# Gate and up tiles as 64-row products in both row halves of the array, the lower half a tile and an eighth behind

### What does this kernel compute?

```python
D_MODEL = 1024; SEQ = 256; DEC_BATCH = 8; DEC_SEQ = 8; DEPTH = 2
D_FF = 2816

def _rmsnorm(x, w):
    xf = x.astype(F32)
    y = xf * lax.rsqrt(jnp.mean(xf * xf, axis=-1, keepdims=True) + NORM_EPS)
    return (y * w.astype(F32)).astype(x.dtype)

def _swiglu(x, w_gate, w_up, w_down):
    return (jax.nn.silu(x @ w_gate) * (x @ w_up)) @ w_down

def _trunk_layer(x, lp, st):
    x = x + 0.5 * _swiglu(_rmsnorm(x, lp['norm_ffn1']), lp['ffn1_gate'], lp['ffn1_up'], lp['ffn1_down'])
    h = _rmsnorm(x, lp['norm_mix'])
    ...
    x = x + mixed @ lp['w_out']
    x = x + 0.5 * _swiglu(_rmsnorm(x, lp['norm_ffn2']), lp['ffn2_gate'], lp['ffn2_up'], lp['ffn2_down'])
    ...
```

### Which lines change?

A product of 128 input features is cut into two of 64, one in each row half of the array. The upper half (partitions 0 to 63) of a tile is made with all its eight blocks first, and the lower half (64 to 127) is added to the same bank later, nine blocks behind (LAG = KT + 1). Products of the two halves alternate in TensorE's queue, each on another bank. At the start of each SwiGLU's loop the upper half runs alone for nine blocks, and at its end the lower half does. The lower half of a tile waits for `upper_done`; the weight slot and the bank are given free at the end of the lower half. Three signals of the mixing block become three stages of one, which frees two semaphores.

```diff
+PAIRED, LAG = 2 * FT - RING, KT + 1
...
-    "rw_P": 1, "kk_rn": 1, "rb": 1, "rw_ops": 1, "kPi": 1, "bPi": 1, "bonus": 1,
+    "rw_P": 1, "kk_rn": 1, "rb": 1, "rw_keyed": ("bPi", "rw_ops", "kPi"), "bonus": 1,
...
+        upper_done = signal("upper_done", 2 * PAIRED)
...
-                def gate_up(i, m):
-                    tile_mm(layer, base + 2 * m, 2 * m, i)
-                    tile_mm(layer, base + 2 * m + 1, 2 * m + 1, i)
+                def half_rows(b, q, k, j):
+
+                    w, v = ((wh, xh), (wh, xl), (wl, xh))[j]
+                    return pe.matmul(ps[:, q, 0:TOK], w[half[b], slot(layer, base + q), k * 128:(k + 1) * 128], v[half[b], k, :],
+                                     start=b == 0 and k == 0 and j == 0, stop=b == 1 and k == KT - 1 and j == 2)
+
+                def upper(q, k, j, i):
+
+                    if k == 0 and j == 0:
+                        pe.wait_ge(lo_ready.sem, layer * UNITS + i * RING + base + q + 1)
+                        if q % 2 == 0:
+                            pe.wait_ge(gu_read.sem, layer * 2 * FT + f * FT + i * 2 + q // 2 - 1)
+                    ins = half_rows(0, q, k, j)
+                    if k == KT - 1 and j == 2:
+                        ins.then_inc(upper_done.sem, 1)
+
+                def lower(q, k, j, i):
+
+                    if k == 0 and j == 0:
+                        pe.wait_ge(upper_done.sem, (layer * 2 + f) * PAIRED + i * RING + q + 1 - RING)
+                    ins = half_rows(1, q, k, j)
+                    if k == KT - 1 and j == 2:
+                        ins.then_inc(unit_used.sem, 1)
+
+                def both_rows(i, before, first=0):
+
+                    for n in range(RING * KT):
+                        behind = n - LAG
+                        for j in range(3):
+                            upper(n // KT, n % KT, j, i)
+                            if behind >= first:
+                                lower(behind // KT % RING, behind % KT, j, i if behind >= 0 else before)
+
+                def lower_rest(i):
+
+                    for n in range(RING * KT - LAG, RING * KT):
+                        for j in range(3):
+                            lower(n // KT, n % KT, j, i)
...
-                with pe.Fori(1, FT // 2) as i:
-                    for m in range(2):
-
-                        pe.wait_ge(gu_read.sem, layer * 2 * FT + f * FT + i * 2 + m - 1)
-                        gate_up(i, m)
+                both_rows(1, 0)
+                with pe.Fori(2, FT // 2) as i:
+                    both_rows(i, i - 1, -LAG)
+                lower_rest(FT // 2 - 1)
```

### Where does the old version spend its time?

How to read it: one execution, slowest core, us unless ns; L and a number is a source line. 1 busy time by engine, 2 the same in 40 slices (tenths; PEclk the granted TensorE clock), 3 DMA queues, 4 the chain that set the end, 5 groups by cost and what they waited for, 6 DMA issues and landing times.

```text
span 1353.3 us, 31424 instructions
## 1 busy us (share of the span) xinstructions
PE 1328.3 (98%) x12584; PEld 1288.1 (95%) x12584; DVE 855.3 (63%) x1327; ACT 692.1 (51%) x995; POOL 77.6 (6%) x113
## 2 busy tenths in 40 slices
PE   7999999999999999999999999999999999999997
PEld 7999999998888999999999999999888899999997
DVE  6656533898876756653376555349988767555533
ACT  6554423757565654443365444347466655444423
POOL 0000000200030100000010000001001310000001
PEclk9999999999999999999999999999999999999999
DMA  8544455322313644444455444443222244544541
GB/s 294 175 147 147 148 155 151 114 79 80 112 50 110 203 153 142 153 155 145 150 189 154 154 141 154 145 151 109 80 79 97 66 158 155 155 148 146 155 141 54
DMA packets 50769, 185.90 MB, mean 137 GB/s; under 512 B 5761, under 2 KB 6273, under 8 KB 50177
## 3 DMA queue, kind: packets, MB, share of 16 engines
q1 hardware_dynamic: 49104, 177.37, 41.5%
q10 hardware_dynamic: 1584, 7.35, 1.5%
HBM read 180.14 MB, written 4.56 MB: 136 GB/s over the span
## 4 chain that ended last, share of the span: by engine, by line
PE 83%; DVE 11%; ACT 3%; issue 2%; DMA 1%; POOL 0%; DVEq 0%; ACTq 0%; POOLq 0%
PE ps L479 26%; PE ps L481 25%; PE ps L480 25%; DVE wl L1592 2%; DVE ar L1749 2%; PE ps L847 1%; DVE ar L1663 1%; PE ps L749 1%; DMA raw<-wts 1%; PE ps L1035 0%; PE ps L1013 0%; DVE ar L1740 0%; ACT ar L1299 0%; ACT wh L1186 0%; PE ps L817 0%
## 5 line engine op out<-in xcount | busy, mean ns | idle before, releaser
L479 PE MATMUL ps<-xh,wh 128*128 128x320 f32 x1952 | 611.2, 313 | 8.2 <-DVE xl L1614 8.2
L1592 DVE TENSOR_TENSOR wl<-raw,wh 128x1024 fp32r<-128x1024 f32 x332 | 407.9, 1230 | 318.1 <-ACT wh L1186 317.8
L481 PE MATMUL ps<-xh,wl 128*128 128x320 f32 x1952 | 603.8, 309 | 0.0
L480 PE MATMUL ps<-xl,wh 128*128 128x320 f32 x1952 | 603.8, 309 | 0.0
L1186 ACT ACTIVATE wh<-raw 128x1024 fp32r<-128x1024 f32 x332 | 349.1, 1054 | 355.6 <-PE ps L481 339.0
L479 PEld LDWEIGHTS ps<-xh,wh 128*128 128x128 f32 x1952 | 367.0, 188 | 19.1 <-issue 9.0
L480 PEld LDWEIGHTS ps<-xl,wh 128*128 128x128 f32 x1952 | 367.2, 188 | 0.5
L481 PEld LDWEIGHTS ps<-xh,wl 128*128 128x128 f32 x1952 | 367.1, 188 | 0.0
L479 PE MATMUL ps<-hid_h,wh 128*128 (+1 forms) x704 | 217.5, 309 | 0.0
L480 PE MATMUL ps<-hid_l,wh 128*128 (+1 forms) x704 | 217.5, 309 | 0.0
L481 PE MATMUL ps<-hid_h,wl 128*128 (+1 forms) x704 | 217.5, 309 | 0.0
(11 more groups left out here) (290 smaller groups left out, 935.2 us busy)
## 6 DMA issues: line engine op xcount, KB each, us to landing
raw<-wts SPq DMA_DIRECT2D x332, 512.0 KB, 3.5
ms<-mst ACTq DMA_DIRECT2D x2, 1440.0 KB, 7.6
mout<-ms ACTq DMA_DIRECT2D x2, 1440.0 KB, 6.6
x<-xT SPq DMA_DIRECT2D x4, 320.0 KB, 4.8
yT<-x SPq DMA_DIRECT2D x4, 320.0 KB, 2.5
cs<-cst SPq DMA_DIRECT2D x1, 652.0 KB, 8.0
pr<-par ACTq DMA_DIRECT2D x1, 429.0 KB, 4.3
pr<-par ACTq DMA_DIRECT2D x1, 425.0 KB, 5.2
```

What stands on the lines that cost most here:

```text
L479: pe.matmul(out, a, rh, start=start, stop=False)
L480: pe.matmul(out, a, rl, start=False, stop=False)
L481: return pe.matmul(out, b, rh, start=False, stop=stop)
L1592: tt(wl[:, s, :], raw_of(layer, n), wh[:, s, :].bitcast(F32), ALU.subtract).then_inc(lo_ready.sem, 1)
```

### How long did it take before?

| | us |
|---|---|
| time, median of 3 runs | 1354.89 (1354.33 to 1355.2) |
| span of the profiled execution | 1353.3 |
| PE busy | 1328.3 (98%) |
| PEld (weight loads, beside the products) busy | 1288.1 (95%) |
| DVE busy | 855.3 (63%) |
| ACT busy | 692.1 (51%) |
| granted TensorE clock, all 40 slices | 0.9 or more |

### What happened to the run time?

Slower: a run takes 1.4% more time than it did.

The changed kernel takes 1374.33 us (1373.56 to 1375.76, 4 runs) where the kernel before takes 1354.61 us in the same comparison (1353.24 to 1355.2): the ratio is 1.0145, with a 95% interval of 1.0132 to 1.0158. It is slower by 19.7 us.

A forecast was written before the change was run, and what follows sets the result against it. TensorE was taken to bound the changed loops: 1354.9 us, less 40 us from pairs, plus 17 us for halves alone and shape changes, gives 1332 us, range 1315 to 1390; faster 0.52, the same 0.04, slower 0.44.

The forecast's parts named there:

- the 13.4 ns between two products: Loops' 128-row products: 146.7 ns between starts, 133.3 ns streaming; one row half could stream while the other changes weights.
- a pair of 64-row products at 136 ns: In the loops, 3,732 of 3,840 products become pairs running together, each saving 10.7 ns, 40 us in all.
- its way to the other side: Rival: each half has its own gap, a pair costs 147 ns, nothing saved, ends cost 17 us: 1372 us; slower overall 0.44.
- (1.26 - 0.43) / 3 = 277 ns: Rival's support: quarter products in four places start every 277 ns, 10 ns over their stream.
- halves on different banks run side by side: Row halves overlap: 16 products of 64*64 took 1.26 us, where one after the other would be 4.3 us.
- two loads fit only if the halves load side by side: A pair's weight loads, 102 ns each; if one follows the other, a pair takes 204 ns, the kernel near 1580 us.
- the halves alone at head and end of the loops cost 16 us: In each of four loops 27 upper and 27 lower products run alone, adding 4.0 us each, 16 us in all.
- About 1 us for changing between shapes: Added cost of changing between product shapes, about 1 us in all.
- no new wait for slots and banks comes: Slot and bank come free 1.1 tiles later, but a tile lasts 3.5 us and a split under 2.5: no new wait.

### Why was the prediction wrong?

The prediction was a faster kernel, 1332 us, in a range from 1315 to 1390 us. The measured 1374.33 us lies in that range but on the other side of the 1354.61 us of the kernel before: slower by 19.7 us.

- The step that failed: it took the 13.4 ns between two products, in which nothing streams, for time that a second row half could fill, and put a pair of 64-row products at 136 ns instead of 146.7 (a saving of 40 us). A pair takes 146.7 ns, and the saving is nil. The main cause of the outcome is that the gap belongs to each row half's own sequence of products, so that cutting the array in two leaves every half with its stream and its gap: with 256 columns instead of 320, both the old 128-row products (120.0 ns) and the pairs of 64-row products (120.0 ns) came at the stream of 106.7 ns and 13 ns, and with 320 columns a half that ran alone came at the same 146.7 ns as a pair. A pair also took the same whether its halves started together or 0.11 us apart, so the gap of one half does not hold up the other. With the saving gone, what the change adds is left: 15.4 us in which only one half of the array works, 1.6 us for changing shape, and 2.4 us of waits.
- The error was one of reasoning and could have been seen ahead. A half that streams while the other changes weights works on its own rows; it doesn't fill the rows that stand idle. Before, all 128 rows idle for 13.4 of 146.7 ns; after, 64 rows idle for 13.4 of 146.7 ns, and the other 64 as well. Only a shorter gap would have saved anything, and nothing in the argument made it shorter. The prediction had this as its way to the other side, at 1372 us, and only judged it the less likely.
- It took that way's support from a row that it misread. The mixing block of the kernel before makes 16 fp32 products of 64*64 in four rounds of four, one in each quarter of the array, in 1.26 us; the prediction took (1.26 - 0.43) / 3 = 277 ns for the distance of two rounds, 0.43 us being how long one product lasts. But the four of a round start 0.02 us after one another from first to last (a round lasts 0.45 us), and the first round and the fourth start 0.81 us apart, so the distance is 270 ns, 3 ns over the stream of 267 ns (two cycles for a column) that the prediction gave them, not 10:

```profile
318.66 0.45 PE L691 MATMUL ps<-ar,cs 64*64 64x320 f32 x4
...
319.47 0.45 PE L691 MATMUL ps<-ar,cs 64*64 64x320 f32 x4
...
410.99 2.05 PE L1035 MATMUL ps<-ar,cs 128*128 128x320 f32 x7
```

  The third line was the better warning: whole-array fp32 products, seven in 2.05 us and 0.43 us each, start (2.05 - 0.43) / 6 = 270 ns apart as well. Four quarters side by side do the work of one whole-array product in the time of one, and no faster.
- That halves on different banks run side by side held: two products in 146.7 ns. That two loads fit only if the halves load side by side held too: two loads of 184 ns each were done in 0.19 us when both halves started together, and with 256 columns the two loads of a pair fitted into its 120 ns. The Trainium skill's page TensorEngine Tiling (Array Packing), section Key Properties, says that different tiles can load weights and multiply in parallel; the trace agrees, since two halves' products take the time of one.
- That the halves alone at head and end of the loops cost 16 us held. With both halves side by side from the first block, in banks of their own, the kernel took 1358.38 us, 16.0 us less than with the lag; 15.4 us of that lie in the loops, 3.84 us in each. This is most of the loss of 19.7 us.
- "About 1 us for changing between shapes" was a little small: the starts around a change show 0.2 us each, eight of them, 1.6 us.
- That no new wait for slots and banks comes held: each of the four loops is one unbroken piece of 144.84 us.
- Not foreseen: 2.4 us more in the mixing block of the second layer, with more waits that the profile puts down to issue. They were seen in one profile of each kernel, and their cause was not tried; the same stretch moved by 1.4 us between two kernels in which its code was that of the kernel before.

The 136 ns for a pair rested on no row of the trace, and no run shows it. The Trainium skill's page TensorE: Matmul & The Clock Gate, section Wait — 56ns, not 53.3ns?, gives back-to-back products, bf16 ones there, as the columns at 2.4 GHz plus about 2.5 ns; an estimate from that page for 320 columns is 135.8 ns. The trace does not agree for these fp32r products, 128-row, 64-row alone or in pairs: it has 146.7 ns, and the measurement decides.

### What carries over to other kernels?

Splitting a full 128-row product into two row halves gave no rate by itself: every half kept the same stream and the same gap here, so the most that two halves side by side reach is what one full product had. Before paying for a head and an end in which half the array stands idle, ask whose idle time is to be filled, and whether the part that becomes free can work in exactly those rows. What did move the distance between products here was the number of columns that a weight load is used for: with a gap of 13.4 ns, 320 columns use 133.3 of 146.7 ns (91%), and 256 columns 106.7 of 120 ns (89%).

### What did the runs show of the hardware?

- fp32r products that each follow a weight load of their own came, at a granted clock of 1.00, at the columns over 2.4 GHz plus 13 ns: 146.7 ns for 320 columns and 120.0 ns for 256, with 128 rows and with 64. Loading 64 instead of 128 weight columns left 146.7 ns.
- In 3.3 us at a granted clock of 0.50, 128-row fp32r products with 320 columns came 266.7 ns apart, the columns over 1.2 GHz and nothing more.
- fp32 products with 320 columns came 270 ns apart at a clock of 1.00, one on the whole array or four on its quarters, each with a weight load of its own: twice the 133.3 ns in which the fp32r products stream as many columns, and 3 ns.
- Two 64-row products on different banks run fully side by side, with their weight loads: with a bank for each half they started together, within the 0.01 us of the timeline. In the changed kernel they ran about 0.11 us apart for whole loops, at the same rate; why they stood apart was not tried.
- A change between 128-row and 64-row products costs 0.2 us each way, spread over the first two products of the new shape. A change between 128 and 64 weight columns with all 128 rows cost nothing: the starts stayed 0.14 and 0.15 us apart.
